# Remote gates as one float32r matmul over stacked rows, with VectorE's scans ahead of the late tiles' measuring

## The diff under test

The gate weights are laid out as 97 rows: three times the two copies of the low-rank gate weights, and the mask row. ScalarE rounds them once; GpSimd turns the last 32 of the 96 into their low part. The low-rank rows of a group are stacked likewise: their rounded part (ScalarE, from PSUM), their low part (VectorE), and the rounded part again (ScalarE). One float32r matmul over 97 rows then makes the gate. The weights and mask rows are loaded on another queue, and the first key scaling moves behind the first tiles' low parts. VectorE's measuring of a group's late tiles moves from the end of the group to behind the next group's scans, and ScalarE scales one of the late tiles earlier. Context is cut.

```diff
@@ -137,7 +137,9 @@
         kx_area = sb("kx_area", [P, 4640])
-        qk_area = sb("qk_area", [P, 2 * GLA_H * M])
+        with ExitStack() as sooner:
+            qk_area = sooner.enter_context(nc.sbuf_tensor("qk_area", [P, 2 * GLA_H * M], F32))
+        qk_area_r = sb("qk_area_r", [P, 2 * GLA_H * M], F32R)
         with ExitStack() as sooner:
@@ -146,6 +148,9 @@
         lr_own = sb("lr_own", [4 * LOWRANK, M])
+        with ExitStack() as sooner:
+            lr_last = sooner.enter_context(nc.sbuf_tensor("lr_last", [6 * LOWRANK + 1, GRP], F32))
+        lr_last_r = sb("lr_last_r", [6 * LOWRANK + 1, GRP], F32R)
         wg_own, bg_own = sb("wg_own", [4 * LOWRANK, GLA_H, P]), sb("bg_own", [P, GLA_H])
@@ -204,15 +209,21 @@
                   split[:, WT // 2, 1, 0:GT * NPAIR * P].rearrange("p (t n) -> p t n", t=GT)]
-        wg_sel = cut(qk_area, 0, NG, NPAIR * P)[0:2 * LOWRANK + 1]
+        LR_ROWS = 2 * LOWRANK
+        LOW, LAST = slice(LR_ROWS, 2 * LR_ROWS), slice(2 * LR_ROWS, 3 * LR_ROWS)
+        wg_raw = cut(qk_area, 0, NG, NPAIR * P)
+        wg_sel = cut(qk_area_r, 0, NG, NPAIR * P)
         at = NG * NPAIR * P
-        lr_r = [qk_area[0:2 * LOWRANK + 1, at + g * GRP:at + (g + 1) * GRP] for g in range(NG - 1)]
-        lr_r += [lr_own[0:2 * LOWRANK + 1, 0:GRP]]
-        outside = [qk_area[2 * LOWRANK:2 * LOWRANK + 1, at:at + (NG - 1) * GRP], lr_own[2 * LOWRANK:2 * LOWRANK + 1, 0:GRP]]
+        lr_r = [qk_area_r[0:3 * LR_ROWS + 1, at + g * GRP:at + (g + 1) * GRP] for g in range(NG - 1)]
+        lr_r += [lr_last_r[:]]
+        OUT_ROW = slice(3 * LR_ROWS, 3 * LR_ROWS + 1)
+        outside = [qk_area[OUT_ROW, at:at + (NG - 1) * GRP], lr_last[OUT_ROW, :]]
+        outside_r = [qk_area_r[OUT_ROW, at:at + (NG - 1) * GRP], lr_last_r[OUT_ROW, :]]
         assert at + (NG - 1) * GRP <= 2 * GLA_H * M
...
         lr_gained = cut(kx_area, 3 * D, KC * NLG, LOWRANK)
+        wg_low = cut(kx_area, 0, NG, NPAIR * P)[LAST]
         wg_rows = kx_area[0:NG * LOWRANK, 4 * D:4 * D + NPAIR * P]
@@ -250,7 +261,7 @@
         early_in, consts_in = sem("early_in"), sem("consts_in")
-        gains_in, first_gains_in = sem("gains_in"), sem("first_gains_in")
+        gains_in = sem("gains_in")
         raw_in = [sem(f"raw_in_{i}") for i in range(RAW)]
@@ -261,8 +272,8 @@
         xln_stored = sem("xln_stored")
-        lr_ready, lr_read, z_ready, keys_ready, kd_turned = (
-            sem(n) for n in ("lr_ready", "lr_read", "z_ready", "keys_ready", "kd_turned"))
+        lr_ready, lr_read, lr_rest, z_ready, keys_ready, kd_turned = (
+            sem(n) for n in ("lr_ready", "lr_read", "lr_rest", "z_ready", "keys_ready", "kd_turned"))
         soft_step, carried, scanned, d_done, kd_done, kd_summed = (
@@ -469,10 +480,12 @@
             sp.dma_start(outside[1], row[:, (NG - 1) * GRP:]).then_inc(rows_in, 16)
+            sp.dma_start(wg_raw[0:3 * LR_ROWS + 1], a["wg_sel"]).then_inc(rows_in, 16)
+            sp.dma_start(wg_low, a["wg_sel"][0:LR_ROWS]).then_inc(rows_in, 16)
             for T in range(3, XPLACES):
                 load_x(T)
-            sp.dma_start(gains[:, 0, :], a["ln_in_g"].partition_broadcast(P)).then_inc(first_gains_in, 16)
-            sp.dma_start(gains[:, 1, :], a["ln_in_b"].partition_broadcast(P)).then_inc(first_gains_in, 16)
+            sp.dma_start(gains[:, 0, :], a["ln_in_g"].partition_broadcast(P)).then_inc(gains_in, 16)
+            sp.dma_start(gains[:, 1, :], a["ln_in_b"].partition_broadcast(P)).then_inc(gains_in, 16)
             sp.dma_start(causal[:], a["causal"]).then_inc(consts_in, 16)
@@ -550,14 +563,18 @@
             pool.wait_ge(early_in, 16)
-            pool.wait_ge(sel_in, 32)
+            pool.wait_ge(sel_in, 16)
             pool.tensor_tensor(lr_gained, lr_raw, g_cols.rearrange("p (n o) -> p n o", o=1).to_broadcast([P, KC * NLG, LOWRANK]),
...
             split_lo(pool, 0)
+            pool.wait_ge(lr_hi, 2)
+            pool.wait_ge(w_lo, 1)
+            pool.tensor_tensor(wg_sel[LAST], wg_low, wg_sel[LAST].bitcast(F32), ALU.subtract).then_inc(lr_lo, 1)
+            pool.wait_ge(lr_lo, 2)
             split_lo(pool, 1)
-            pool.wait_ge(first_gains_in, 32)
+            pool.wait_ge(gains_in, 32)
             for g in range(NG):
@@ -641,7 +658,9 @@
                 act.wait_ge(lr_ready, g + 1)
-                act.activation(lr_r[g][0:2 * LOWRANK, :], ps[0:2 * LOWRANK, LR_BANK, 0:GRP], ACT.Copy).then_inc(lr_read, 1)
+                act.activation(lr_r[g][0:LR_ROWS, :], ps[0:LR_ROWS, LR_BANK, 0:GRP], ACT.Copy).then_inc(lr_read, 1)
+                act.wait_ge(lr_read, 2 * g + 1)
+                act.activation(lr_r[g][LAST, :], lr_r[g][0:LR_ROWS, :].bitcast(F32), ACT.Copy).then_inc(lr_read, 1)
 
@@ -666,7 +685,6 @@
             act.dma_start(ident[:], a["ident"]).then_inc(ident_in, 16)
-            act.dma_start(wg_sel, a["wg_sel"]).then_inc(sel_in, 16)
             act.dma_start(early[:], a["early"]).then_inc(early_in, 16)
@@ -679,7 +697,11 @@
             split_hi(act, 0)
+            act.wait_ge(rows_in, 16 * 5)
+            act.activation(wg_sel[0:3 * LR_ROWS + 1], wg_raw[0:3 * LR_ROWS + 1], ACT.Copy).then_inc(lr_hi, 1)
             split_hi(act, 1)
+            for flat, rounded in zip(outside, outside_r):
+                act.activation(rounded, flat, ACT.Copy).then_inc(lr_hi, 1)
             root_x(GT)
@@ -714,11 +736,14 @@
                 split_x_hi(1)
+                for T in NORMED_LATE[g - 1][:1] if g else ():
+                    root_x(T)
+                    scale_x(T)
                 if g < NG - 1:
...
                 split_x_hi(2)
-                for T in NORMED_LATE[g - 1] if g else ():
+                for T in NORMED_LATE[g - 1][1:] if g else ():
                     root_x(T)
@@ -1008,6 +1033,11 @@
 
+            def low_rank_lo(g):
+                dve.wait_ge(lr_read, 2 * g + 1)
+                dve.tensor_tensor(lr_r[g][LOW], ps[0:LR_ROWS, LR_BANK, 0:GRP], lr_r[g][0:LR_ROWS].bitcast(F32),
+                                  ALU.subtract).then_inc(lr_rest, 1)
+
             def add_sums(g, p):
@@ -1042,9 +1072,9 @@
             turn_lo(0)
-            scale_keys(0)
             turn_lo(1)
             turn_lo(2)
+            scale_keys(0)
             dve.wait_ge(lr_shifted, 1)
@@ -1052,6 +1082,7 @@
                               ALU.add).then_inc(bg_set, 1)
+            low_rank_lo(0)
             measure_x(GT + 1)
@@ -1069,6 +1100,8 @@
                                            ALU.add, ALU.add).then_inc(scanned, 1)
+                for T in NORMED_LATE[g - 1] if g else ():
+                    measure_x(T)
                 if g:
@@ -1088,6 +1121,8 @@
                 for p in range(NPAIR):
+                    if p and g < NG - 1:
+                        low_rank_lo(g + 1)
                     dve.wait_ge(kd_hi, NPAIR * g + p + 1)
@@ -1102,13 +1137,11 @@
                 add_sums(g, 0)
-                for T in NORMED_LATE[g]:
-                    measure_x(T)
             whole = kx.rearrange("p d (i n) -> p d i n", i=NPAIR)
...
                 dve.wait_ge(kx_read, 2 * (NG - 1) + p + 1)
-                dve.wait_ge(first_gains_in, 32)
+                dve.wait_ge(gains_in, 32)
                 for d in range(2):
@@ -1318,7 +1351,7 @@
             dve.wait_ge(xln_in, 16 * NTILE)
-            dve.wait_ge(gains_in, 32)
+            dve.wait_ge(gains_in, 64)
             def x1_lo_parts(t):
@@ -1360,7 +1393,7 @@
 
-            dve.wait_ge(gains_in, 64)
+            dve.wait_ge(gains_in, 96)
             for t in range(NTILE):
@@ -1411,20 +1444,24 @@
                 pe.wait_ge(xt_lo, 2 * GT * (g + 1))
-                need(pe, lr_read, g)
-                low_rank(ps[0:2 * LOWRANK, LR_BANK, 0:GRP], g, 1,
+                need(pe, lr_rest, g)
+                low_rank(ps[0:LR_ROWS, LR_BANK, 0:GRP], g, 1,
                          [pair_of(xt_remote[g % 2], kc) for kc in range(KC)]).then_inc(lr_ready, 1)
...
             def gate(g, p):
-                pe.wait_ge(lr_read, g + 1)
+                pe.wait_ge(lr_read, 2 * (g + 1))
+                pe.wait_ge(lr_rest, g + 1)
+                if g == 0:
+                    pe.wait_ge(lr_lo, 2)
+                    pe.wait_ge(lr_hi, 4)
                 need(pe, kd_lo, NPAIR * (g - 1) + p + 1)
-                pe.matmul(ps[:, z_bank(g, p), 0:GRP], wg_sel[:, g, p * P:(p + 1) * P], lr_r[g],
+                pe.matmul(ps[:, z_bank(g, p), 0:GRP], wg_sel[0:3 * LR_ROWS + 1, g, p * P:(p + 1) * P], lr_r[g],
                           start=True, stop=True).then_inc(z_ready, 1)
...
                 pe.wait_ge(early_in, 16)
-                pe.wait_ge(sel_in, 32)
+                pe.wait_ge(sel_in, 16)
                 for kc in range(KC):
@@ -1450,7 +1487,7 @@
                 pe.wait_ge(lr_spread, 1)
-                pe.wait_ge(rows_in, 16 * 3)
+                pe.wait_ge(rows_in, 16 * 5)
                 for p in range(NPAIR):
@@ -1941,7 +1978,7 @@
         places = bias_places(core)
```

(2 more changed lines are left out.)

## The computation

```python
x = layer_norm(x, ln_in_g, ln_in_b)
proj = x @ w_in[l]
gq, gk, gv, gg, glr, nq, nk, nv = jnp.split(proj, pts, axis=-1)
...
lr_f, lr_b = jnp.split(lr, 2, axis=-1)
la_f = jax.nn.log_sigmoid((lr_f @ w_gate_fwd + b_gate_fwd).astype(jnp.float32)) / GLA_TAU
la_b = jax.nn.log_sigmoid((lr_b @ w_gate_bwd + b_gate_bwd).astype(jnp.float32)) / GLA_TAU
...
b = jnp.cumsum(log_a.reshape(B, H, n, GLA_CHUNK, dk), axis=3)
...
u = jnp.einsum('bhnjd,bhnjv->nbhdv', k_end, v)
```

## The kernel as it stood

| | before |
|---|---|
| median of 2 executions, us | 724.42 |
| profiled execution, us | 722.63 |
| its span, slowest core, us | 720.8 (cores 716.5 to 720.8) |
| PE busy, us | 671.0 (93%) |
| DVE, ACT, POOL busy, us | 355.4, 334.2, 350.6 |
| PE busy in 36 to 60, 60 to 85, 85 to 110, 110 to 135 us | 23.27, 23.29, 22.44, 23.84 |
| PE busy in 160 to 260, 260 to 440, 440 to 720 us | 99.28, 169.64, 265.88 |

### Its profile

How to read it: one execution, slowest core, us unless ns; L and a number is a source line. 1 busy time by engine, 2 the same in 40 slices (tenths; PEclk the granted TensorE clock), 3 DMA queues, 4 the chain that set the end, 5 groups by cost and what they waited for, 6 DMA issues and landing times.

```text
span 720.8 us, 9909 instructions; the slowest of 8 cores (716.5 to 720.8 us)
## 1 busy us (share of the span) xinstructions
PE 671.0 (93%) x3906; PEld 571.2 (79%) x3906; DVE 355.4 (49%) x573; ACT 334.2 (46%) x607; POOL 350.6 (49%) x163
## 2 busy tenths in 40 slices
PE   3899999989999999998888997999999999999995
PEld 3688767869887999775656775999999999877763
DVE  5777976686117400004885229366566666400008
ACT  3566667653254623108776232355545545422210
POOL 2247497756235526212002250377777777755640
PEclk9999999999999999996999998899999999999998
DMA  8942200432623023304650501544444344333402
GB/s 225 259 135 78 79 1 1 114 111 88 181 74 116 31 88 125 109 1 138 211 144 21 188 30 19 185 120 146 145 141 150 119 150 143 120 143 122 141 30 78
DMA packets 25264, 81.13 MB, mean 113 GB/s; under 512 B 3469, under 2 KB 4190, under 8 KB 25218
## 3 DMA queue, kind: packets, MB, share of 16 engines
q1 hardware_dynamic: 24886, 80.21, 35.8%
q10 hardware_dynamic: 332, 0.29, 0.2%
HBM read 76.27 MB, written 2.81 MB: 110 GB/s over the span
## 4 chain that ended last, share of the span: by engine, by line
PE 75%; DVE 12%; ACT 6%; issue 5%; DMA 1%; POOLq 0%; POOL 0%; DVEq 0%; SPq 0%; ACTq 0%
PE ps L110 22%; PE ps L112 21%; PE ps L111 21%; DVE stats L970 4%; ACT big L861 1%; PE ps L1387 1%; DVE kx_area L1024 1%; PE ps L1713 1%; PE ps L1646 1%; PE ps L1396 1%; PE ps L1397 1%; DMA big<-in_x_remote 1%; ACT big L870 1%; ACT big L879 1%; DVE big_r L1003 1%
## 5 line engine op out<-in xcount | busy, mean ns | idle before, releaser
L432 POOL TENSOR_TENSOR w_split<-w_raw,w_split 128x1024 fp32r<-128x1024 f32 x94 | 229.9, 2449 | 194.4 <-ACT w_split L425 194.4
L425 ACT ACTIVATE w_split<-w_raw 128x1024 fp32r<-128x1024 f32 x94 | 99.1, 1054 | 108.3 <-PE ps L112 105.1
L110 PE MATMUL ps<-mid_r,w_split 128*128 128x344 f32 x352 | 113.7, 323 | 2.8 <-DVE mid_r L1338 2.8
L111 PE MATMUL ps<-mid_r,w_split 128*128 128x344 f32 x352 | 113.2, 322 | 0.0
L112 PE MATMUL ps<-mid_r,w_split 128*128 128x344 f32 x352 | 113.1, 321 | 0.0
L110 PE MATMUL ps<-w_split,big_r 128*128 128x512 f32 (+2 forms) x260 | 103.5, 398 | 2.1 <-POOL w_split L432 1.6
L112 PE MATMUL ps<-w_split,big_r 128*128 128x512 f32 (+2 forms) x260 | 102.4, 394 | 0.0
L111 PE MATMUL ps<-w_split,big_r 128*128 128x512 f32 (+2 forms) x260 | 102.3, 393 | 0.0
L110 PEld LDWEIGHTS ps<-mid_r,w_split 128*128 128x128 f32 x352 | 67.0, 190 | 3.1 <-DVE mid_r L1338 3.1
L111 PEld LDWEIGHTS ps<-mid_r,w_split 128*128 128x128 f32 x352 | 67.1, 190 | 0.0
L112 PEld LDWEIGHTS ps<-mid_r,w_split 128*128 128x128 f32 x352 | 66.9, 190 | 0.0
(11 more groups left out here) (212 smaller groups left out, 1310.8 us busy)
## 6 DMA issues: line engine op xcount, KB each, us to landing
w_raw<-in_w_units SPq DMA_DIRECT2D x100, 512.0 KB, 3.5
big<-in_bias SPq DMA_DIRECT2D x24, 304.0 KB, 3.3
big<-in_x_remote SPq DMA_DIRECT2D x9, 448.0 KB
w_split_x<-in_x_window SPq DMA_DIRECT2D x6, 512.0 KB, 11.7
vg_area<-in_x_remote SPq DMA_DIRECT2D x6, 448.0 KB
qk_area<-vg_area SPq DMA_DIRECT2D x4, 344.0 KB, 5.2
gains<-in_ln_g SPq DMA_DIRECT2D x2, 512.0 KB, 5.4
gains<-in_ln_b SPq DMA_DIRECT2D x2, 512.0 KB, 6.5
```

What stands on the lines that cost most here:

```text
L110: pe.matmul(out, lh, rh, start=first, stop=False)
L111: pe.matmul(out, lh, rl, start=False, stop=False)
L425: act.activation(w_of(n)[0], raw_of(n), ACT.Copy).then_inc(w_hi, 1)
L432: pool.tensor_tensor(lo, raw_of(n), hi.bitcast(F32), ALU.subtract).then_inc(w_lo, 1)
```

## On the chip

Change in run time: +2.2%.

| | before | after |
|---|---|---|
| median, us | 724.63 (10 executions) | 743.31 (11 executions) |
| ratio, 95% interval | | 1.022, 1.0173 to 1.0267 |
| profiled execution, us | 722.63 | 742.99 |
| its span, slowest core, us | 720.8 | 740.8 |
| spans of all cores, us | 716.5 to 720.8 | 729.8 to 740.8 |

A forecast was written before the change was run, and what follows sets the result against it. TensorE was taken to bound the remote stage (21 to 160 us). Gains of 5.6 us over four groups, 0.9 for the first two gates and 1.0 at the start sum to 7.5 us: 716.9 us, range 711.5 to 721.5.

The forecast's parts named there:

- Start of the kernel: Before the first gate: VectorE's first key scaling (2.54 us) moves back, the low-rank product starts earlier, 1 us is kept.
- the way to a slower kernel: At the start, enlarged gate-weight load and rounding delay the first gate some 3 us: 727 us; slower by over 2%, chance 0.01.
- The faster gates: Remote stage, TensorE: 0.77 us per gate becomes 0.23; eight gates of groups 1 to 4 give 4.3 us, first two 0.9.
- The order: Remote groups, VectorE: scans before late-tile measuring start up to 2.8 us earlier, against TensorE's 5.0 us of scan waits.
- The sum: Whole kernel: 5.6 us over four groups (1.4 each), 0.9 for the first two gates, 1.0 at the start: 7.5 us.

## Looking back

### Why the prediction was wrong

**What decided the outcome: one load of 97 rows.** The change loads the stacked gate weights, 97 rows and 485 KB, in one transfer. It was in flight from 5.4 to some 38.5 us, 15 GB/s, while the core moved 157 to 210 GB/s in all; TensorE waited 16.3 us for it at the start, and all else followed late. With that one load cut in 96 rows and 1 row and nothing else touched, the wait is gone, and the kernel takes 717.8 to 720.2 us against 736.2 to 739.3, in executions in which no core's granted clock is below 0.95. The changed loads put alone into the kernel of before made it take 742.0 us at the least, 754.8 us in the median. 97 is prime: 81 + 16 rows gave no wait (cores 712.0 to 719.1 us), 83 + 14 rows gave 14.3 us of it (726.2 to 731.2 us on the six cores that kept their clock). The Trainium skill states the rule in "DMA: Bandwidth & Descriptors", section "Why a DMA increments its semaphore by 16 and not by 1": a transfer runs on the largest number of engines, up to 16, that divides the slowest dimension of both of its sides. By that rule 97 and 83 rows go to one engine, 81 to nine and 96 to sixteen; the waits of the four cuts agree, and no view here counts the engines of one transfer.

**Start of the kernel: the step that failed.** The prediction counted 1.0 us of gain there, since the first key scaling moves out of the way, and put the wait for the enlarged load at nothing. The low-rank product did start earlier (18.06 against 20.08 us on core 6), but the next product stood still for the load, and the first gate came 15.7 us late on core 2 and 17.8 on core 6. I had named the enlarged load as the way to a slower kernel, but with 3 us of delay, 727 us, and a chance of 0.01 for slower by over 2%. I looked at its bytes, not at its row count; the kernel's own loads of 114-row tiles are cut in 112 and 2 rows, and that cut was there to be read. Most of the loss stayed to the end. On core 6, with a granted clock of 0.98 in both kernels, it was 17.8 us at the first gate, 13.6 at the own tokens' product behind the remote groups, and 11.1 at the end (729.8 against 718.7 us); on core 2 15.7, 12.5 and 12.4. What the median of 18.7 us has beyond that goes with the granted clock: of the 12 recorded executions the five in which no core is below 0.95 took 736.2 to 739.3 us, and six in which two to four cores are at 0.926 to 0.934 took 743.0 to 746.1. In the profiled one the two last cores had 0.84 from 54 to 240 us, where cores 2 and 3 had 0.97 and 0.99. The kernel of before shows such cores too, in 10 of the 19 executions that were taken beside the experiments (735.6 to 743.5 us). Whether the change makes them more frequent was not tried and stays open.

**The faster gates: near in size, wrong in worth, and the second step that failed.** The prediction held that TensorE bounds the remote groups, so that its time saved there counts: 0.77 us for a gate in float32, 0.23 us in float32r. A later gate is 0.39 us instead of 0.84, the first two 0.63 instead of 1.34. But TensorE's time there was worth nothing: with the new order and the old gates the own tokens' product starts at 154.09 us, with both at 154.87. Of the 4.3 us counted, 3.7 came back as scan waits (1.0 us with the order alone, 4.7 with the gates too). ScalarE's new second copy of the low-rank rows, counted at 0.3 us, takes 0.49, and it stands ahead of the rounding of the second key part, for which VectorE waits. So VectorE reaches the low part of the second keys 3.43 us behind that of the first, with the order alone 2.75 us, and goes on from there to the scan without a pause. VectorE's own new subtraction, 0.5 us as counted, lies where it would wait for ScalarE in any case. That the copy is the cause is read from these rows and was not tried by itself. The gates alone, without the new order, even cost 4.7 us up to that product (164.41 against 159.68 us), with scan waits of 12.0 us against 5.0.

**The order: right, and about the size.** The prediction had VectorE's scans start up to 2.8 us earlier and TensorE wait for the sums behind them instead. With the order alone the scan waits fell from 5.0 to 1.0 us and the kernel took 718.3 us, 0.9916 of before. The transposes hardly waited for the sums behind the scans: TensorE's short stops at them are 1.6 us in all, and the profile puts them down to no engine.

**The sum.** I kept 1.4 us per group for gates and order together, 5.6 us. On core 2 the stretch from the first gate to the own tokens' product took 129.6 us before, and 125.2 in the whole change with the load in two: 4.4 us, which the order alone gives too (125.1 us). The term of the start isn't there even with the load in two: the first gate starts at 29.67 instead of 30.11 us on core 2, at 28.75 instead of 28.62 on core 6. With the load in two the profiled execution took 717.8 us, close to the predicted 716.9, and that is luck: the new order by itself took 718.1 to 718.8 us, so the start and the gates are not where the gain came from. The ratio of the kernel with the load in two to the kernel before isn't even clear of 1 (0.9961, 0.9919 to 1.0002): in six of its ten executions some cores had a clock of 0.935 to 0.947.

### What to carry to other kernels

Before costing a load by its bytes, take its row count apart: with a prime number of rows, 97 or 83, 415 to 485 KB took 30 us and more here, and the loads behind were issued late. A row more for a mask or a constant is enough; load it by itself. And work taken from an engine pays only where that engine is what ends the wait: here VectorE ended it, fed by ScalarE, and the reordering of VectorE gave all the gain that a cheaper TensorE product did not. A copy put on another engine to make that product cheaper has to be followed to the wait at its end.

### What the runs showed of the hardware

- While the slow transfer is on its way, others are slow even in being issued: 11.40 us for a 32-row load behind 97 rows, 9.31 us behind 83 rows, 0.32 us behind 96 + 1. With the 97 rows on ScalarE's queue that load was issued in 0.32 us again, but six token loads of SyncE's queue took 11.96 us from 10.31 us on, where they had taken 2.91: another queue puts the hold off and doesn't lift it.
- One of VectorE's normalising steps, which take 0.76 us elsewhere, took 2.86 us in the changed kernel with the load in two, while GpSimd was at work. The timelines of VectorE and of GpSimd, core 2:

```profile
97.52 2.86 DVE L1020 TENSOR_SCALAR vg_area<-vg_area,agg,rstd 114x1024 f32<-114x1024 f32 x1
...
101.73 0.76 DVE L1020 TENSOR_SCALAR vg_area<-vg_area,agg,rstd 114x1024 f32<-114x1024 f32 x1
```

```profile
97.43 2.39 POOL L557 TENSOR_TENSOR w_split_x<-w_split_x,gains 128x1024 f32<-128x1024 f32 x1
```

  It begins just after GpSimd's and ends 0.6 us behind it, its own length nearly. The same step took 2.09 us with the order alone and a like one 1.47 us in the kernel before, each time ending 0.5 to 0.6 us behind GpSimd's. It lies ahead of the longest scan wait, 2.96 us, but doesn't explain it: with the order alone it and the next one take as long, from the start of the first to the end of the second (4.91 against 4.97 us), and the wait there is 0.95 us. That VectorE and GpSimd hinder each other is read from these times, not tried. The Trainium skill, "GPSIMD Engine Reference", section "8. Key points", says that the two share their SBUF interfaces and contend for them in some instructions of VectorE; the trace agrees.
- A wait of a few microseconds can cost more than itself: around the 3.0 us wait for a scan in the changed kernel the granted clock of core 2 was 0.58 from 120 to 126 us, so at 1.2 GHz for most of it, with 1.00 (2.4 GHz) ahead and 0.96 behind. In the kernel with the gates alone the first matmul behind a 3.67 us wait took 0.66 us instead of 0.42. It doesn't always: in the changed kernel with the load in two, core 2 kept 1.00 around the same wait of 2.96 us, and the first matmul behind it took 0.42 us.
